# Two feed-forward down projections by seven products: sums made earlier, products reordered, and index queries cut to 384 tokens

## What was changed

- The fourth sums (A11 minus S3) of steps 0 to 4 are made by GpSimd while the gate and up projections run, each as soon as its pair of sums is there, in other buffers; the last one (256 columns) is made by VectorE at the start of the down stage.
- `LOADED` puts all of the second and sixth product first, then the fifth and first; the second and third kept pieces of the seventh product are loaded after four pieces of those.
- The low part of the "last" operands is made by VectorE instead of GpSimd.
- For tokens 256 to 511, first column half: instead of GpSimd scaling E and adding it to X ("ahead"), and VectorE adding the fourth product to X, VectorE writes the sum of product four and E into the PSUM banks of the seventh product ("begun"), which then accumulates onto it.
- The modulation tiles: in both stages VectorE adds the gate tiles after the low part of piece (6, 1); in round 5 the two operations on the shift gain come after piece (7, 3), with the gain's load issued later into another buffer.
- Index queries are computed for tokens 128 to 511 alone: in the second two of their four column blocks 48 matmuls have 384 columns instead of 512 (the first two, done with the head of the stage, keep 512), and rotation and copies take 384 columns in all four.

```diff
-LOADED = [(2, 0), (6, 0), (2, 1), (6, 1), (5, 0), (1, 0), (2, 2), (6, 2), (5, 1), (1, 1), (2, 3), (6, 3),
-          (5, 2), (1, 2), (2, 4), (6, 4), (5, 3), (1, 3), (2, 5), (6, 5), (5, 4), (5, 5), (7, 2), (1, 4), (1, 5), (7, 3),
+LOADED = [(2, 0), (6, 0), (2, 1), (6, 1), (2, 2), (6, 2), (2, 3), (6, 3), (2, 4), (6, 4), (2, 5), (6, 5),
+          (5, 0), (1, 0), (5, 1), (1, 1), (7, 2), (5, 2), (1, 2), (7, 3), (5, 3), (1, 3), (5, 4), (5, 5), (1, 4), (1, 5),
           (4, 0), (4, 1), (4, 2), (4, 3), (4, 4), (4, 5),
...
# TensorE, the index queries
-            fm(h, side_bank())
+            fm(h, side_bank(), P)
...
# VectorE, down_by_products
+        def last(i):
+            w.wait_ge(*at("last", f, "hi", i))
+            w.wait_ge(*at("mm", i0 + LOADED.index((1, i))))
+            w.wait_ge(*at("fourth", f, i))
+            tt(U8R[:, S3, pair(i), :], fourth_sum(m, i), U8R[:, A11, pair(i), :].bitcast(F32), ALU.subtract, "last", f, i)
+
+        done()
+        tt(fourth_sum(m, 5), U8[:, A11, pair(5), :], U8[:, S3, pair(5), :], ALU.subtract, "fourth", f, 5)
         upto(2, 1)
         near(0)
         upto(6, 1)
+        if r == 5:
+            w.wait_ge(*at("gp", r))
+            w.wait_ge(*at("t0", r))
+            tt(GP[:, :, :], GP[:, :, :], m["T0"][:, :, :], ALU.add, "gate", r)
+        else:
+            tiles(r)
+        upto(2, 2)
         near(1)
-        upto(5, 0)
-        tiles(r)
-        t.mark("dve", "tiles", r)
-        upto(2, 2)
+        upto(6, 2)
         near(2)
...
         w.wait_ge(*at("product", r, 4, 1))
         for row in range(2):
+            tt(PS[:, 2 + row, :], PS[:, row, :], E[:, row, :], ALU.add, "begun", r, row)
+        upto(3, 2)
+        done()
+        for row in range(2):
             scaled(row, 0)
...
-        for row in range(2):
-            w.wait_ge(*at("ahead", r, row))
-            onto(2 + row, 0, row)
...
# GpSimd
-    def down_by_products(r, f):
-        first = {2: F3, 3: F4}[f] + 2 * FK
-        w.wait_ge(*at("mm", first - 1))
-        w.wait_ge(*at("U", f, PAIRED - 1))
-        for i in range(6):
-            if i == 5:
-                w.wait_ge(*at("mm", first + LOADED.index((6, 0))))
+    def fourth_sums(f):
+        for i in range(5):
+            w.wait_ge(*at("sums", f, 2 * i + 1))
             tt(fourth_sum(m, i), U8[:, A11, pair(i), :], U8[:, S3, pair(i), :], ALU.subtract, "fourth", f, i)
-        for i in range(6):
-            w.wait_ge(*at("last", f, "hi", i))
-            w.wait_ge(*at("mm", first + LOADED.index((1, i))))
-            tt(m["U8R"][:, S3, pair(i), :], fourth_sum(m, i), m["U8R"][:, A11, pair(i), :].bitcast(F32), ALU.subtract,
-               "last", f, i)
-        for row in range(2):
-            w.wait_ge(*at("with six", r, row))
-            tt(E[:, row, :], E[:, row, :], GP[:, 0, :], ALU.mult)
-            w.wait_ge(*here("pool"))
-            half = X[:, 2 + row, 0:512]
-            tt(half, half, E[:, row, :], ALU.add, "ahead", r, row)
```

More of the change, by code:

```diff
@@ L351, in fourth_sum @@
 def fourth_sum(m, i):
-    return m["TS"][:, 8:9, 0:256] if i == 5 else m["S4"][:, 2 * i:2 * i + 2, :]
+    if i == 5:
+        return m["S4"][:, :, :]
+    return two_halves(m["ADA"][:, i, :] if i < 2 else (m["ASUM"][:, :], m["COS"], m["TS"][:, 8, :])[i - 2])
 def pair(i):
@@ L488, in side_bank, with fm @@
         return (at_i["side"] - 1) % 2
-    def fm(x, b):
+    def fm(x, b, t0=0):
         hi, lo, name = x
+        cols = slice(t0, T)
         behind.quarter = 0
@@ L500, in fm @@
                 w.wait_ge(*at(*name, k))
-            pe.matmul(PS[:, b, :], wh[:, k, :], hi[:, k, :], start=k == 0, stop=False)
-            pe.matmul(PS[:, b, :], wh[:, k, :], lo[:, k, :], start=False, stop=False)
+            pe.matmul(PS[:, b, cols], wh[:, k, :], hi[:, k, cols], start=k == 0, stop=False)
+            pe.matmul(PS[:, b, cols], wh[:, k, :], lo[:, k, cols], start=False, stop=False)
             if k < nk - 1:
-                pe.matmul(PS[:, b, :], wl[:, k, :], hi[:, k, :], start=False, stop=False)
+                pe.matmul(PS[:, b, cols], wl[:, k, :], hi[:, k, cols], start=False, stop=False)
             else:
-                pe.matmul(PS[:, b, :], wl[:, k, :], hi[:, k, :], start=False, stop=True).then_inc(*tick("pe", "mm", i))
+                pe.matmul(PS[:, b, cols], wl[:, k, :], hi[:, k, cols], start=False, stop=True).then_inc(*tick("pe", "mm", i))
             if k % 2:
@@ L627, in piece @@
                 elif i == 0:
-                    w.wait_ge(*at({4: "second", 3: "sum", 7: "difference"}[mul], r, row))
+                    w.wait_ge(*at({4: "second", 3: "sum", 7: "begun"}[mul], r, row))
                 for e, j in enumerate(steps_of(i)):
@@ L631, in piece @@
                     w.wait_ge(*at(*left_ready(f, mul, j)))
-                    pe.matmul(PS[:, b, :], hi[:, j, ts], wh[:, e, :], start=j == 0 and mul not in (4, 3), stop=False,
+                    pe.matmul(PS[:, b, :], hi[:, j, ts], wh[:, e, :], start=j == 0 and mul not in (4, 3, 7), stop=False,
                               skip_group_check=True)
@@ L946, in take_s, with rope @@
         return 2 + (ring["s"] - 1) % 3
-    def rope(j, source, key, n=P):
+    def rope(j, source, key, n=P, t0=0):
         b = yield from behind.bank()
@@ L951, in rope @@
         clear(b)
-        pe.matmul(PS[0:n, b, :], C[0:n, C_R2:C_R2 + n], xs[j][0:n, :], start=True, stop=True).then_inc(*tick("pe", "rot", *key))
+        pe.matmul(PS[0:n, b, t0:T], C[0:n, C_R2:C_R2 + n], xs[j][0:n, t0:T], start=True, stop=True).then_inc(
+            *tick("pe", "rot", *key))
         free[b] = ("turned", *key)
@@ L1131, in tensor_program @@
         if c > 1:
-            fm(h, side_bank())
+            fm(h, side_bank(), P)
         j = take_x() if c else first_qi
-        behind.work.append(rope(j, ("copied", "qi", c), ("qi", c)))
+        behind.work.append(rope(j, ("copied", "qi", c), ("qi", c), P, P))
     behind.work.append(indexer())
@@ L1349, in second @@
         def second():
-            w.wait_ge(*at("tiles", r))
+            w.wait_ge(*at("last", f, 1))
             w.wait_ge(*at("product", r, 2, 1))
@@ L1356, in down_by_products @@
         near(0)
+        upto(6, 1)
         near(1)
-        upto(6, 1)
+        upto(2, 2)
         near(2)
+        upto(6, 2)
+        near(3)
+        upto(2, 3)
+        near(4)
+        upto(6, 3)
+        near(5)
+        upto(2, 4)
+        later(0)
+        upto(6, 4)
+        later(1)
+        upto(6, 5)
+        later(2)
         upto(5, 0)
-        near(3)
+        later(3)
         upto(1, 0)
-        near(4)
-        upto(2, 2)
[L1365 to L1368, removed]
-        last(0)
[L1370 to L1374, removed]
+        later(4)
+        upto(1, 1)
+        last(0)
+        later(5)
+        upto(5, 2)
         last(1)
-        upto(2, 4)
-        later(3)
-        upto(6, 4)
+        upto(5, 3)
         last(2)
-        upto(2, 5)
-        later(4)
         upto(5, 4)
+        second()
         last(3)
-        upto(7, 2)
-        later(5)
         upto(1, 4)
-        second()
+        last(4)
         upto(4, 0)
-        last(4)
-        upto(4, 1)
         last(5)
@@ L1764, in v_tile, with copied @@
         held[j] = False
-    def copied(i, b, key, turned, n=P, scale=1.0):
+    def copied(i, b, key, turned, n=P, scale=1.0, t0=0):
         j = take_x(turned)
         w.wait_ge(*at("mm", i))
-        act(xs[j][0:n], PS[0:n, b, :], ACT.Copy, "copied", *key, scale=scale)
+        act(xs[j][0:n, t0:T], PS[0:n, b, t0:T], ACT.Copy, "copied", *key, scale=scale)
         return j
@@ L1826, in scalar_program @@
     t.mark("act", "ev", DSA)
-    first_qi = copied(DSA + 1, 0, ("qi", 0), ("roped", "qi", 0))
+    first_qi = copied(DSA + 1, 0, ("qi", 0), ("roped", "qi", 0), t0=P)
     t.mark("act", "ev", DSA + 1)
@@ L1833, in scalar_program @@
             i, b = (fm(), side_bank()) if c > 1 else (DSA + 2, 1)
-            j = copied(i, b, ("qi", c), ("roped", "qi", c))
+            j = copied(i, b, ("qi", c), ("roped", "qi", c), t0=P)
             t.mark("act", "ev", i)
@@ L1973, in tiles @@
     def tiles(r):
-        T0, T1, GA = m["T0"], m["T1t"], m["GA"]
-        if r in GATED:
+        T0, T1, GA = m["T0"], m["T1t"], m["GB" if r == 5 else "GA"]
+        if r in GATED and r != 5:
             w.wait_ge(*at("gp", r))
@@ L2194, in down_by_products @@
         upto(6, 1)
+        if r == 5:
[4 more added lines that the diff above has]
+            tiles(r)
+        upto(2, 2)
         near(1)
-        upto(5, 0)
-        tiles(r)
-        t.mark("dve", "tiles", r)
-        upto(2, 2)
+        upto(6, 2)
         near(2)
-        upto(5, 1)
-        later(0)
-        upto(1, 1)
+        upto(2, 3)
         near(3)
[L2205 to L2209, removed]
+        upto(6, 3)
         near(4)
@@ L2213, in down_by_products @@
         upto(6, 4)
+        later(0)
+        upto(6, 5)
+        later(1)
+        upto(5, 0)
+        later(2)
+        upto(1, 0)
         later(3)
```

(86 more changed lines are left out.)

## The program it belongs to

```python
def _swiglu(h, w_gate, w_up, w_down):          # h 512x1024, hidden 2816
    return (jax.nn.silu(h @ w_gate) * (h @ w_up)) @ w_down

def _dsa_mixer(h, positions, w_in, ...):       # layer 0
    ...
    qi = _rope(qi, positions)                  # 8 index heads of 64
    ki = _rope(_layernorm(ki, ...), positions)
    topk = min(TOPK_MAX, T // 4)               # 128 of 512 keys
    # per block of 128 queries:
    score = jnp.einsum('bqhs,bqh->bqs', jax.nn.relu(s), wib)
    score = jnp.where(causal[None], score, -jnp.inf)
    _, sel = lax.top_k(score, topk)
    ...

for i in range(2):
    mod = silu(c) @ ada_w[i] + ada_b[i]
    h = _rmsnorm(x, norm1_g[i]) * (1.0 + sc1) + sh1
    x = x + g1 * mixer(h)
    h = _rmsnorm(x, norm2_g[i]) * (1.0 + sc2) + sh2
    x = x + g2 * _swiglu(h, w_gate[i], w_up[i], w_down[i])
```

## Baseline

| | before |
| --- | --- |
| median of 3 runs | 2697.18 us (2692.41 to 2697.91) |
| profiled execution | 2700.13 us, span 2698.3 us |
| PE busy | 2639.2 us, 98% |
| DVE busy | 1423.9 us, 53% |
| ACT busy | 976.8 us, 36% |
| POOL busy | 839.0 us, 31% |
| share of the chain that ended last | PE 86%, DVE 8%, ACT 3% |
| seven-product stage of round 5 begins | 2038.79 us |
| seven-product stage of round 7 begins | 2583.00 us |
| granted TensorE clock, 2036 to 2076 us | 0.96 of full speed |
| granted TensorE clock, all other 40 us parts of both stages | 1.00 |

### One profiled run, no edit

One profiled execution on the slowest core, in us unless ns is written; L12 is line 12 of the kernel. 1 busy time (PEld: TensorE's weight loads), 2 busy tenths in 40 slices (PEclk: granted clock), 3 DMA queues, 4 the chain that ended last, 5 costly groups with the idle time before them and its releaser, 6 DMA issues.

```text
span 2698.3 us, 30653 instructions
## 1 busy us (share of the span) xinstructions
PE 2639.2 (98%) x12494; PEld 2143.9 (79%) x12494; DVE 1423.9 (53%) x1993; ACT 976.8 (36%) x1577; POOL 839.0 (31%) x676
## 2 busy tenths in 40 slices
PE   8999999999999999999999999999999999999999
PEld 7878888878777778887788666788887888888877
DVE  4344256666666444544525598463337854633376
ACT  4222244334444323422224334542224532422244
POOL 6564015675445567076600242010002100000021
PEclk9999999999999999999999998999999999999999
DMA  6544344444333355254433216899435633333345
GB/s 174 159 145 125 100 117 131 130 123 114 106 105 102 107 165 168 80 153 144 133 130 93 55 55 154 226 256 269 118 95 176 196 88 90 126 101 100 95 151 180
DMA packets 408622, 359.95 MB, mean 133 GB/s; under 512 B 16485, under 2 KB 336225, under 8 KB 408449
## 3 DMA queue, kind: packets, MB, share of 16 engines
q1 hardware_dynamic: 372720, 257.63, 32.4%
q0 software_dynamic: 34224, 98.78, 13.8%
q10 hardware_dynamic: 1536, 1.58, 0.2%
HBM read 354.23 MB, written 48.27 MB: 149 GB/s over the span
## 4 chain that ended last, share of the span: by engine, by line
PE 86%; DVE 8%; ACT 3%; POOL 1%; DMA 1%; issue 1%; SPq 0%; DVEq 0%; ACTq 0%; POOLq 0%
PE PS L501 18%; PE PS L502 18%; PE PS L504 16%; PE PS L579 4%; PE PS L581 4%; PE PS L580 4%; PE PS L506 2%; PE PS L632 2%; PE PS L634 2%; PE PS L635 2%; PE PS L1088 1%; PE PS L538 1%; PE PS L540 1%; PE PS L539 1%; PE PS L1060 1%; DVE WL L1892 1%
## 5 line engine op out<-in xcount | busy, mean ns | idle before, releaser
L501 PE MATMUL PS<-HH,WH 128*128 128x512 f32 x2248 | 900.0, 400 | 0.1
L502 PE MATMUL PS<-HL,WH 128*128 128x512 f32 x2248 | 877.3, 390 | 0.0
L504 PE MATMUL PS<-HH,WL 128*128 128x512 f32 x1967 | 768.4, 391 | 0.0
L1892 DVE TENSOR_TENSOR WL<-RAW,WH 128x1024 fp32r<-128x1024 f32 (+1 forms) x306 | 409.7, 1341 | 527.9 <-ACT WH L1179 527.5
L501 PEld LDWEIGHTS PS<-HH,WH 128*128 128x128 f32 x2248 | 423.6, 188 | 111.4 <-issue 26.6
L502 PEld LDWEIGHTS PS<-HL,WH 128*128 128x128 f32 x2248 | 423.7, 188 | 89.1 <-issue 5.3
L1179 ACT ACTIVATE WH<-RAW 128x1024 fp32r<-128x1024 f32 (+1 forms) x318 | 330.6, 1041 | 423.2 <-PE PS L506 351.2
L504 PEld LDWEIGHTS PS<-HH,WL 128*128 128x128 f32 x1967 | 370.2, 188 | 78.6
L2895 POOL TENSOR_SCALAR ADA<-ADA,CA 128x512 f32<-128x512 f32 x168 | 292.2, 1739 | 10.6 <-DMA ADA<-in_ada_w 3.0
L1892 DVE TENSOR_TENSOR WLr<-RAWD,WHr 128x1024 fp32r<-128x1024 f32 (+1 forms) x122 | 157.9, 1299 | 180.8 <-ACT WHr L1179 180.7
L2892 POOL TENSOR_TENSOR ASUM<-ASUM,ADA 128x512 f32<-128x512 f32 x168 | 230.6, 1373 | 14.0
(11 more groups left out here) (400 smaller groups left out, 3891.4 us busy)
## 6 DMA issues: line engine op xcount, KB each, us to landing
ADA<-in_ada_w POOLq DMA_DIRECT2D x192, 256.0 KB, 3.2
RAW<-in_ffn_w_gate SPq DMA_DIRECT2D x88, 512.0 KB, 4.0
RAW<-in_ffn_w_up SPq DMA_DIRECT2D x88, 512.0 KB, 3.9
RAW<-in_w_in SPq DMA_DIRECT2D x84, 512.0 KB, 4.0
RAWD<-in_ffn_w_down SPq DMA_DIRECT2D x74, 512.0 KB, 3.4
sum<-in_ffn_w_down POOLq DMA_DIRECT2D x12, 2816.0 KB, 23.0
RAWD<-sum SPq DMA_DIRECT2D x40, 512.0 KB, 3.8
RAW<-in_conv_w_in SPq DMA_DIRECT2D x24, 512.0 KB, 3.8
```

The source lines that it names most:

```text
L501: pe.matmul(PS[:, b, :], wh[:, k, :], hi[:, k, :], start=k == 0, stop=False)
L502: pe.matmul(PS[:, b, :], wh[:, k, :], lo[:, k, :], start=False, stop=False)
L504: pe.matmul(PS[:, b, :], wl[:, k, :], hi[:, k, :], start=False, stop=False)
L1892: return v.tensor_tensor(out, x, y, op).then_inc(*tick("dve", *event))
```

## On the chip

Change in run time: -0.62%.

| | before | after |
| --- | --- | --- |
| median | 2696.14 us (2692.41 to 2697.91, 4 runs) | 2678.82 us (2677.98 to 2679.96, 4 runs) |
| ratio, 95% interval | | 0.9938 [0.9921, 0.9955] |
| profiled execution, span | 2700.13, 2698.3 us | 2679.96, 2677.8 us |
| PE busy | 2639.2 us, 98% | 2631.9 us, 98% |
| VectorE, low parts of down pieces (WLr), mean of 122 | 1299 ns | 1179 ns |

The change made the kernel 17.3 us faster by the medians. The interval of the ratio goes from 12.1 to 21.3 us, since executions of the kernel before lie up to some ten us apart.

What follows compares the result with a forecast made beforehand. TensorE, busy 98% of the span, was taken to bound the kernel. From 2697.2 us, 10 us for the stages and 2.6 us for the index queries came off, giving 2684.6 us, range 2678 to 2691.5.

Steps and rivals of the forecast that it cites:

- TensorE bounds the kernel and loses time only at late low parts: Seven-product stages: TensorE, busy 98% of the span, stands still only for late weight low parts, 11.5 us in 11 waits.
- The first three stalls of each stage should go: Start of both seven-product stages: moving GpSimd's sums into the gate and up projections removes these stalls, about 8 us.
- 0.1 us for each restart: TensorE after each wait in the seven-product stages: a restart costs 0.1 us beyond the wait, making the gaps about 12.6 us.
- The stall of round 5 behind the tile operations: Round 5 stage: spreading the tile operations takes this stall, about 2 us, or part of it.
- the last one of each stage: Last stall of each stage, behind a 4.86 us load whose buffer came free late: moving kept pieces gains some 1 us.
- 1 us kept back for the gate tiles: Seven-product stages: 1 us held back from the gain for new short waits on gate tiles, now wanted earlier.
- Ten us for the stages: Both seven-product stages: about 8, about 2 and some 1 us gained, 1 us kept back, giving 10 us.
- The index queries, 2.6 us: Index query matmuls: 128 columns fewer save 0.055 us each, 2.6 us over 48 matmuls.
- The feared way to a slower kernel: Each stage: VectorE's "last" parts and earlier tile waits stall TensorE 6 us more, giving 2706 us; slower had chance 0.03.

## Looking back

### Why the prediction was right, and where it was too small

The prediction put the changed kernel at 2684.6 us, 12.6 us under the kernel before, in a range of 2678 to 2691.5. It measured 2678.82 us, 17.3 less by the medians: inside the range, 0.8 us from its lower end. The way the time is gained was foreseen; the size of several terms was not.

**The main cause.** Most of the gain is in the two seven-product stages, 13.5 us (8.0 in round 5 and 5.5 in round 7). While GpSimd made its fourth sums there, VectorE's 1024-element subtractions took 2.31 us instead of 1.21, the low parts of the weight pieces came late, and TensorE stood still. Two runs show it. With nothing but the sums put back to the start of the down stage, the changed kernel took 2684.66 us and its stages grew by 2.9 and 3.5 us; with nothing but the sums moved out of the kernel before (and the small moves that the buffers asked for), it took 2685.45 us beside 2693.96, and its stages shrank by 5.9 and 4.4 us. The two effects overlap: with the sums still late, the new order and the rest of the change shorten the stages by 5.1 and 2.0 us; on top of early sums they add 2.1 and 1.1. The 2.1 us of round 5 are less than what the kernel with early sums lost to a stall of its own making, behind its shift-gain operations (a wait of 2.59 us and half clock after it), so no gain of the new order is shown there. The parts of the change beside the sums (order of pieces, the "last" low parts on VectorE, the "begun" sums, the places of the tiles) were not run one by one.

The Trainium skill, in "SBUF — State Buffer", section "SBUF: two separate sides", says that the port pair that VectorE and GpSimd share is "an exclusive lock, not a bandwidth split", and that it also binds a VectorE operation with two SBUF inputs while a GpSimd operation reads SBUF. The trace agrees in that each holds up the other: both sides here read two operands from SBUF, VectorE's operation grew from 1.21 to 2.31 us and GpSimd's from 1.30 to 2.27. The two engines did not exclude each other for the whole of their operations, though: with the sums put back, the subtractions of VectorE start 2.23 us apart, with one of GpSimd's in each such period, and both alone add up to 2.51.

**TensorE bounds the kernel and loses time only at late low parts: right.** It is busy 98% of either span. The waits for low parts in these stages fell from 11.5 us in 11 to 2.4 us in 3.

**The first three stalls of each stage should go: right.** All six are gone. They held 6.9 us of waiting; with the prediction's own 0.1 us for each restart that is 7.5, where it put "about 8". The stall of round 5 behind the tile operations is gone too, and so is the last one of each stage, which hung on a raw buffer freed late by a kept piece. In the old order with early sums that last one still showed, 0.72 us in round 7, against 1.08 and 0.94 in the two traces of the kernel before.

**1 us kept back for the gate tiles: too little.** They are wanted before their load has landed. VectorE idles 2.78 and 1.82 us for it, and TensorE then waits 1.60 and 0.64 us, 2.2 us in all.

**Ten us for the stages: too small, by three prices.** The first is that of a restart, 0.1 us beyond its wait in the prediction. The prediction saw that the first matmul after a wait takes 0.50 us instead of 0.39, and left out that matmuls overlap: each takes 0.39 us, but in a stream they start 0.23 us apart, so a wait counted from the end of the last one leaves out 0.16 us. In the rows below the matmul ahead of the wait starts at 2056.55, the one behind it at 2059.12 and the next at 2059.46: two intervals of 2.57 and 0.34 us where a stream has 0.23 each, 2.45 us lost beside a wait of 2.19. Over all eleven waits the mean is 0.27 us beyond the wait, and eight restarts saved bring 2.2 us and not 0.8. The second is the last stall of each stage, put at some 1 us for both: they held 0.88 and 1.08 us, and both are gone. The third was left out of the sum. The granted clock of 0.96 in 2036 to 2076 us stood in the table of the kernel before, and the matmuls show where it is lost. Timeline of TensorE in the kernel before, around its 2.19 us wait:

```profile
2056.55 0.39 PE L635 MATMUL PS<-WLr,HX 128*128 128x512 f32 x1
2059.12 0.50 PE L632 MATMUL PS<-WHr,HX 128*128 128x512 f32 x1 [2.19 <-DVE WLr L1892]
2059.46 0.40 PE L634 MATMUL PS<-WHr,U8R 128*128 128x512 f32 x1
...
2060.62 0.58 PE L632 MATMUL PS<-WHr,HX 128*128 128x512 f32 x1
2061.00 0.63 PE L634 MATMUL PS<-WHr,U8R 128*128 128x512 f32 x1
...
2063.56 0.63 PE L634 MATMUL PS<-WHr,U8R 128*128 128x512 f32 x1
2063.99 0.44 PE L635 MATMUL PS<-WLr,U8R 128*128 128x512 f32 x1
```

From 2060.62 to 2063.99 us eight matmuls start 0.42 us apart instead of 0.23, that is at 1.2 GHz instead of 2.4 (granted clock 0.50 in 2061 to 2064 us). Eight intervals at full clock take 8 x 0.227 = 1.8 us and these took 3.37, so the stretch costs 1.6 us. Both stages of the changed kernel ran at a granted clock of 1.00. Sum of what was measured: 9.1 us of waits, 2.2 of restarts and 1.6 of clock make 12.9 of the 13.5 us; the other 0.6 are not assigned to anything.

**The index queries, 2.6 us: right.** From the first mixer's output product to the first index score the wide kernels take 461.7 to 461.8 us and the narrow ones 459.0 to 459.1, 2.7 us. With the index queries alone cut, the kernel took 2688.94 us beside 2693.96, 5.0 us less, with an interval from 2.2 to 7.3 us, which holds the 2.7. A further gain in the attention part is possible and not shown: that part took 214.6 to 221.4 us with wide queries and 211.6 to 216.5 with narrow ones, but the longest and the shortest of these ran at granted clocks of 0.94 and 0.98, which alone is an estimated 9 us (221.4 x 0.06 less 211.6 x 0.02). Its 4.8 us wait of TensorE for the first exponentials came in three of four traces with wide queries and in none of four with narrow ones.

**The sum.** Stages and queries come to 13.5 + 2.7 = 16.2 us, where 12.6 had been forecast. The medians moved by 17.3 us; the kernel before alone ranges over 2687 to 2700 us in all its runs, so the 1.1 us between the two are not assigned to anything. The feared way to a slower kernel, six us of new waits in each stage, came to 1.6 and 0.6. (Its 2706 us is 2697.2 + 12 - 2.6, which is 2706.6.)

### What to carry to other kernels

When an engine off the critical path works at the same time as the one that feeds it, compare the duration of one and the same instruction in both conditions before counting busy time: here 1.21 against 2.31 us was most of the case. Work of such an engine belongs where its neighbour has slack, even if nothing waits for it there. In pricing a stall of TensorE, take the length of the whole stage with and without it rather than the idle time alone: a stall cost 0.27 us more than its wait, mostly since the trace counts the wait from the end of a matmul that the next one would have overlapped, and one in round 5 another 1.6 us of lower clock. An operation pulled forward needs its load pulled forward as well.

### What the runs showed of the hardware

A wait of TensorE of some 2 us can be followed by a stretch at half clock, and need not be. In the kernel before the 2.19 us wait was followed by eight matmuls at the low clock, beginning 1.5 us after the restart; in its second trace a wait of 2.15 us was followed at once by seven; with the sums moved early a wait of 2.59 us, in another place, was followed at once by such a stretch; with the index queries alone cut the same wait of 2.19 us, in the same place, was followed by none, and that stage took 114.5 us instead of 116.3. Granted clock and busy time in six us around the wait, first in the kernel before (length, then busy us of PE, PEld, DVE, ACT and POOL, clock, DMA share, GB/s):

```profile
2059.00:2065.00 6.00, 5.88 (x19) 4.70 (x20) 3.95 (x5) 1.60 (x3) 0.00 (x0) 0.72 0.64 219
```

and with the index queries alone cut:

```profile
2044.00:2050.00 6.00, 5.86 (x26) 4.82 (x27) 5.11 (x6) 1.62 (x3) 1.05 (x1) 1.00 0.71 227
```

PE is busy for the same time in both, but runs 19 matmuls in one and 26 in the other.
